# Shorter routing operations, experts sorted before the second token table, and place 0 turned in steps, in a two-layer mixture-of-experts trunk

## What was changed

- Ranking in a group: instead of two 4x4 comparisons with a mask, a sum and a reduction (256 elements each), six comparisons of the pairs, spread among the waits of the group choice, and one reduction over 192 elements.
- The positions stay one too high, and the constant they are compared with starts at 1, so a subtraction goes. A table of one place is read in one operation.
- `sort_experts` moves from behind the gates to between `tokens(l, 0)` and `one_hots(l, 1)`.
- Place 0 is turned in four steps of two transposes; ScalarE and VectorE copy each pair as it comes, and its first product takes the pairs in that order. Place 1 is turned between the second and third step of that product, and table 2 sits ahead of the fourth. The fillers ahead of place 0 go from two to six. `xT_half(1)`, `times_up(0)` and `whole_table(l, 0)` move.
- Stores of h's tiles 2 and 3 and expert 1's gate weights wait for the sort; layer 0's wait of the weights for gather 1 goes; the broadcasts are issued behind gathers 1 and 3.

```diff
             sp ...
-                for t in range(T + 1):
-                    if t < T: ... store h t
-                    if t: ... store xhat t-1
-                if l == 0:
-                    sp.wait_ge(mix_banked, 2 * T)
-                    load_expert(0, 1, 1, parts="g")
-                if l == 0:
-                    sp.wait_ge(xg_in[1], 16)
+                store_h(0)
+                store_h(1)
+                for t in range(T):
+                    store_xhat(t)
                 sp.wait_ge(xhat_stored, 16 * T * (l + 1))
                 sp.wait_ge(logits_ready, 2 * (l + 1))
-                sp.wait_ge(ids_ready, l + 1)
+                sp.wait_ge(sort_ready, 2 * l + 1)
+                if l == 0:
+                    sp.wait_ge(mix_banked, 2 * T)
+                    load_expert(0, 1, 1, parts="g")
+                store_h(2)
+                store_h(3)
             pool ...
                 pool.wait_ge(h_ready, T * (l + 1))
-                load_gate(l, 1)
-                if l: ... nfin
-                if l == 0: ... load_cols(2), load_cols(3), load_gate(1, 0)
...
+                    if e == 1:
+                        load_gate(l, 1)
+                    if l and e == 3: ... nfin
+                    if l == 0 and e == 3: ... load_cols(2), load_cols(3), load_gate(1, 0)
             dve, route(l) ...
-                dve.tensor_tensor(gt4, bj, bi, ALU.is_gt)
-                link(dve.tensor_tensor(eq4, bj, bi, ALU.is_equal))
-                link(dve.tensor_tensor(eqt..., cst[:, C_JLT:C_JLT + 16]..., ALU.mult))
-                link(dve.tensor_tensor(gtt, gtt, eqt, ALU.add))
-                link(dve.tensor_reduce(rank, gtt..., AX.X, ALU.add))
+                dve.tensor_reduce(gm, g3, AX.X, ALU.max).then_inc(link_dve, 1)
+                first_beats(1)
+                linked()
+                dve.tensor_tensor(v3, g3, gm..., ALU.is_equal).then_inc(link_dve, 1)
+                later_beats(1)
+                linked()
...
+                link(dve.tensor_reduce(rank, beat..., AX.X, ALU.add))
                 link(dve.scalar_tensor_tensor(posm, pos3, 1.0, sel3, ALU.add, ALU.mult))
-                link(dve.tensor_scalar(posm, posm, -1.0, None, ALU.add))
                 one_hots(l, 0)
                 tokens(l, 0)
+                link(dve.tensor_copy(cnt, ps2[:, T * E:T * E + E]))
+                if l == 0:
+                    mod_waits(dve, NPC - 1)
+                sort_experts(l)
                 one_hots(l, 1)
                 tokens(l, 1)
             dve, expert_loop(l) ...
-                sort_experts(l)
-                xT_half(0, 0, 0)
+                for s in range(STEPS):
+                    if s % 2 == 0:
+                        step_wait(dve, step_banked, xT_banked, l, s + 1)
+                    k = STEPS + s
+                    step_inc(dve.tensor_scalar(xgT[:, 0, k, :], step_ps(k), ...), step_dve, xT_dve, s)
                 room(l)
-                xT_half(1, 1, 0)
                 by_place(posS, posm)
                 one_hots(l, 2)
+                xT_half(1, 1, 0)
                 one_hots(l, 3)
                 tokens(l, 2)
                 one_hots(l, 4)
                 one_hots(l, 5)
+                times_up(0, 0, 0)
                 sorted_gates(l)
                 tokens_and_gates(l, 0)
-                times_up(0, 0, 0)
             pe ...
-                            if e == 0 and k == 5:
-                                token_table(l, 2)
-                            if e == 1 and k == 4:
+                            if e == 1 and k == 7:
                                 whole_table(l, 0)
...
+                def turn_in_steps():
+                    pe.wait_ge(xg_in[0], 16 * gathers(l, 0))
...
+                    pe.wait_ge(sort_ready, 2 * l + 1)
+                    for s in range(STEPS):
+                        for k in STEP_KS[s]:
+                            ins = pe.transpose(step_ps(k), xg[:, 0, :]...[:, k, :], ident)
+                        step_inc(ins, step_banked, xT_banked, s)
+                def product_in_steps():
+                    pe.wait_ge(gu_in[0], 64 * (l * (E // 4) + 1))
+                    for s in range(STEPS):
+                        if s == 2:
+                            turn_in(1, 1, 0)
+                        if s == 3:
+                            token_table(l, 2)
+                        for k in STEP_KS[s]:
+                            step_wait(pe, ...)
+                            ins = pe.matmul(gu_ps[0]..., xgT[:, 0, k, :], w_gu(0)[:, :, k, :], ...)
+                    ins.then_inc(gu_done, 1)
-                keep_clock(2)
-                turn_in(0, 0, 0)
-                turn_in(1, 1, 0)
-                first_product(0, 0, 0)
+                keep_clock(6)
+                turn_in_steps()
+                product_in_steps()
```

More of the change, by code:

```diff
@@ L73 @@
 ROUNDS = SEQ // P - 1
-C_ID, C_DIST, C_SLOT, C_ONE, C_TOK, C_JLT, C_FST, C_PICK, C_KEY, C_RANK, C_EID, C_HI, C_SEL, C_END = (
-    0, 128, 384, 512, 640, 648, 664, 668, 669, 683, 697, 711, 712, 728)
+STEPS = 4
+STEP_KS = [(0, 1), (4, 5), (2, 3), (6, 7)]
+C_ID, C_DIST, C_SLOT, C_ONE, C_TOK, C_FST, C_PICK, C_KEY, C_RANK, C_EID, C_HI, C_SEL, C_END = (
+    0, 128, 384, 514, 642, 650, 654, 656, 670, 684, 698, 700, 716)
+C_NTH = C_SLOT + 1
 POOL_MAX = 16
@@ L310, in trunk @@
         table_banked, table_ready = sem("table_banked"), sem("table_ready")
-        flag_ready = sem("flag_ready")
-        ids_ready = sem("ids_ready")
+        sort_ready = sem("sort_ready")
         xg_clear = sem("xg_clear")
@@ L321, in trunk @@
         back_banked, back_added = sem("back_banked"), sem("back_added")
-        nfin_in = sem("nfin_in")
+        acc_in = sem("acc_in")
         out_ready, out_stored = sem("out_ready"), sem("out_stored")
@@ L415, in turned_ps, with step_ps, step_wait, step_inc @@
             return psY if isinstance(e, int) and e == 1 else psA
+        def step_ps(k):
+            banks = ((psA[:, 0:512], psA[:, 512:1024]), (ps2[:, :], psY[:, 512:1024]))[k % STEPS // 2]
+            return banks[k // STEPS][:, k % 2 * P:(k % 2 + 1) * P]
+        def step_wait(eng, steps, whole, l, s):
+            if s < STEPS - 1:
+                eng.wait_ge(steps, (STEPS - 1) * l + s + 1)
+            else:
+                eng.wait_ge(whole, turns(l, 0))
+        def step_inc(ins, steps, whole, s):
+            ins.then_inc(steps if s < STEPS - 1 else whole, 1)
         block = ctx.enter_context(nc.Block())
         def overflow_sync(sp, l):
-            sp.wait_ge(flag_ready, l + 1)
+            sp.wait_ge(sort_ready, 2 * l + 2)
             most = sp.value_load(flag[0:1, l:l + 1], min_val=0, max_val=SEQ)
@@ L529, in _, with store_h, store_xhat @@
             for l in range(LAYERS):
-                for t in range(T + 1):
[L532 to L537, removed]
+                def store_h(t):
+                    sp.wait_ge(h_ready, l * T + t + 1)
+                    sp.dma_start(h_dram[l][t * P:(t + 1) * P, :], h[:, t, :]).then_inc(h_stored, 16)
+                def store_xhat(t):
+                    sp.wait_ge(xhat_ready, (2 * l + 1) * T + t + 1)
+                    sp.dma_start(xhat_dram[l][t * P:(t + 1) * P, :], xhat[:, t, :]).then_inc(xhat_stored, 16)
+                store_h(0)
+                store_h(1)
+                for t in range(T):
+                    store_xhat(t)
+                sp.wait_ge(xhat_stored, 16 * T * (l + 1))
+                sp.wait_ge(logits_ready, 2 * (l + 1))
+                sp.wait_ge(sort_ready, 2 * l + 1)
                 if l == 0:
@@ L603, in load_gate @@
                 pool.dma_start(gbc[:, :] if half else gmix[l], mod_dram[l:l + 1, off:off + D].partition_broadcast(P)
-                               .rearrange("p a d -> p (a d)")).then_inc(gbc_in, 16)
+                               .rearrange("p a d -> p (a d)")).then_inc(acc_in if l > half else gbc_in, 16)
             pool.wait_ge(first_read, PAIRS - 1)
@@ L672, in _ @@
                             bounds_check=SEQ - 1, oob_is_err=False).then_inc(xg_in[row_buf(e)], 16)
+                    if e == 1:
+                        load_gate(l, 1)
+                    if l and e == 3:
+                        pool.dma_start(nfin, norm_final.rearrange("(a d) -> a d", a=1).partition_broadcast(P)
+                                       .rearrange("p a d -> p (a d)")).then_inc(acc_in, 16)
+                    if l == 0 and e == 3:
+                        load_cols(2)
+                        load_cols(3)
+                        mod_waits(pool, NPC - 1)
+                        load_gate(1, 0)
                     if e >= 4:
@@ L679, in _ @@
                     pool.wait_ge(y_out[j], 16 * SCATTERS[j] * (l + 1))
-                pool.wait_ge(flag_ready, l + 1)
+                pool.wait_ge(sort_ready, 2 * l + 2)
                 most = pool.value_load(flag[0:1, l:l + 1], min_val=0, max_val=SEQ)
@@ L823, in empty @@
                     act.wait_ge(proj_act, act_before[m + 1])
```

(130 more changed lines are left out.)

34 lines of the change are left out of this document (5 added, 29 removed).

## The program it belongs to

```python
def grouped_moe(h, w_router, b_router, w_gate, w_up, w_down):
    t = h.reshape(b * s, d)                                    # 512 x 1024
    scores = sigmoid(t @ w_router)                             # 16 experts
    biased = (scores + b_router).reshape(-1, 4, 4)             # 4 groups of 4
    best_group = argmax(top_k(biased, 2)[0].sum(-1), -1)
    in_group = best_group[:, None] == arange(4)[None, :]
    masked = where(in_group[:, :, None], biased, -inf).reshape(-1, 16)
    _, idx = top_k(masked, 2)                                  # ties: the lower index
    wts = take_along_axis(scores, idx, axis=-1)
    wts = wts / wts.sum(axis=-1, keepdims=True)
    gates = sum(one_hot(idx, 16) * wts[..., None], axis=1)
    for e in range(16):
        hid = silu(t @ w_gate[e]) * (t @ w_up[e])              # 256 wide
        out = out + gates[:, e:e + 1] * (hid @ w_down[e])
    return out

for layer in range(2):
    h = h + g1 * mix(rms_norm(h, norm_mix) * (1 + sc1) + sh1)
    h = h + g2 * grouped_moe(rms_norm(h, norm_ffn) * (1 + sc2) + sh2, ...)
return rms_norm(h, norm_final)
```

## The kernel as it stood

| | |
|---|---|
| median of 3 runs | 661.55 us (661.39 to 662.57) |
| the profiled execution | 660.03 us, span 658.3 us |
| TensorE (PE) busy | 618.1 us, 94% of the span |
| VectorE (DVE) busy | 352.5 us, 54% |
| ScalarE (ACT) busy | 164.9 us, 25% |
| chain that ended last | PE 81%, DVE 11%, DMA 4%, issue 2% |

### Its profile

The page is one execution under the profiler, slowest core; times in us unless marked ns, Lnnn a source line. Parts: engine busy times, 40 slices in busy tenths (PEclk is TensorE's granted clock), DMA queues, the critical chain, the costliest instruction groups (busy, mean ns, idle before and its releaser), DMA issues.

```text
span 658.3 us, 8101 instructions
## 1 busy us (share of the span) xinstructions
PE 618.1 (94%) x2775; PEld 316.4 (48%) x2775; DVE 352.5 (54%) x704; ACT 164.9 (25%) x413; POOL 89.5 (14%) x77
## 2 busy tenths in 40 slices
PE   4999999999999996899999999999699999999994
PEld 3455544444444443455544454368345554445442
DVE  3206497979997656865423132264796432313216
ACT  5100322323333322212112121142421211212113
POOL 0020000100000104122313211000122121321100
PEclk9999999999999998999999999999899999999998
DMA  8999986798788887799999999583779999999954
GB/s 317 363 363 352 384 300 235 237 382 299 261 308 298 327 292 234 251 407 374 342 350 358 336 338 311 186 320 151 256 247 405 378 354 339 371 346 332 320 166 166
DMA packets 68327, 203.37 MB, mean 309 GB/s; under 512 B 9449, under 2 KB 18781, under 8 KB 68284
## 3 DMA queue, kind: packets, MB, share of 16 engines
q1 hardware_dynamic: 58980, 183.63, 75.2%
q0 software_dynamic: 8656, 18.49, 11.3%
q10 hardware_dynamic: 648, 0.71, 0.3%
HBM read 189.90 MB, written 22.59 MB: 323 GB/s over the span
## 4 chain that ended last, share of the span: by engine, by line
PE 81%; DVE 11%; DMA 4%; issue 2%; ACT 1%; ACTq 0%; DVEq 0%; POOLq 0%
PE ps L1945 18%; PE psY L1763 12%; PE psY L1981 10%; PE ps L1934 7%; PE psY L1823 4%; PE psY L1976 4%; PE psA L1919 3%; PE psY L1665 2%; PE psA L1665 2%; PE psA L1823 2%; DVE acc L991 2%; PE ps L2030 2%; DMA work<-xhat_dram,work 1%; PE ps L1638 1%; PE ps L1682 1%
## 5 line engine op out<-in xcount | busy, mean ns | idle before, releaser
L1945 PE MATMUL ps<-ring,work 128*128 128x512 f32 x288 | 128.0, 595 | 0.0
L991 DVE SCALAR_TENSOR_TENSOR acc<-adaw,cond,acc 128x1024 f32<-128x1024 f32 x70 | 89.9, 1285 | 9.4 <-DMA adaw<-in_w_ada_dram 7.5
L1945 PEld LDWEIGHTS ps<-ring,work 128*128 128x128 f32 x288 | 53.9, 190 | 65.7 <-issue 65.7
L1763 PE MATMUL psY<-xu,ring 128*128 128x512 f32 x192 | 85.3, 598 | 0.0
L1449 DVE TENSOR_TENSOR work<-work,ps 128x256 f32<-128x256 f32 (+1 forms) x32 | 11.9, 372 | 128.3 <-ACT work L894 106.2
L894 ACT ACTIVATE work<-ps 128x256 f32<-128x256 f32 (+1 forms) x32 | 11.0, 344 | 232.9 <-PE ps L1945 164.6
L1981 PE MATMUL psY<-ring,work 128*128 128x512 f32 x144 | 64.8, 592 | 0.0
L1763 PEld LDWEIGHTS psY<-xu,ring 128*128 128x128 f32 x192 | 35.6, 190 | 43.6 <-issue 43.4
L656 POOL DMA_INDIRECT h_dram<-work x20 | 33.1, 1656 | 153.2 <-DVE work L1482 75.7
L1482 DVE SCALAR_TENSOR_TENSOR work<-psY,work,gbc 128x512 f32<-128x512 f32 x40 | 28.2, 747 | 33.2 <-PE psY L1981 33.2
L887 ACT ACTIVATE work<-psA,modc,scl 128x128 f32<-128x128 f32 x96 | 36.1, 456 | 36.3 <-PE psA L1919 36.3
(11 more groups left out here) (274 smaller groups left out, 748.5 us busy)
## 6 DMA issues: line engine op xcount, KB each, us to landing
adaw<-in_w_ada_dram SPq DMA_DIRECT2D x84, 512.0 KB, 5.4
ring<-in_w_gate_dram SPq DMA_DIRECT2D x48, 512.0 KB, 8.7
ring<-in_w_up_dram SPq DMA_DIRECT2D x48, 512.0 KB, 16.1
ring<-in_w_down_dram SPq DMA_DIRECT2D x48, 512.0 KB, 11.4
xu<-in_w_gate_dram SPq DMA_DIRECT2D x16, 512.0 KB, 8.6
xu<-in_w_up_dram SPq DMA_DIRECT2D x16, 512.0 KB, 16.1
xu<-in_w_down_dram SPq DMA_DIRECT2D x16, 512.0 KB, 15.1
work<-in_w_ada_dram SPq DMA_DIRECT2D x12, 512.0 KB, 9.9
```

What stands on the lines that cost most here:

```text
L991: dve.scalar_tensor_tensor(total, adaw[:, n % ABUF, :], cond[:, k:k + 1], total if k else brow[:, :], ALU.mult, ALU.add).then_inc(mac_step, 1)
L1763: ins = pe.matmul(bank, wt, uT[:, k, :], start=(k == 0), stop=(k == KD - 1))
L1945: ins = pe.matmul(gu_ps[j % 2][:, :].rearrange("p (a f) -> p a f", a=2), xgT[:, col_buf(e), k, :], w_gu(j % 4)[:, :, k, :], start=(k == 0) ...
```

## Measured

New time over old: 1.0131, so slower.

The changed kernel takes 670.0 us (median of 4 runs, 667.81 to 671.17), the kernel before 661.47 us (4 runs). The ratio is 1.0131, 95% interval 1.0103 to 1.0158: 7 to 10 us slower, 8.5 by the medians. The profiled execution of the changed kernel took 671.17 us, the slowest of its four, and its span is 669.4 us; with 658.3 us before, the traces differ by 11.1 us, more than the medians do.

What follows compares the result with a forecast made beforehand. TensorE was taken as the limit once the expert loop is under way; about +1 us in layer 0 and up to +2.5 us in layer 1, together +2, gave 663.4 us, range 659.3 to 666.5.

Steps and rivals of the forecast that it cites:

- Shorter routing: Each layer's routing: comparisons and sum save 1.6 us, dropped subtraction and one-step token copy 0.4; gather 0 starts about 2 us earlier.
- The sort ahead of table 1 gives them back there: Routing: the 2.2 us sort, moved ahead of table 1, returns the 2 us; table 1's product stays near 260.9.
- Six fillers outlast gather 0: Ahead of place 0: twelve filler records take 5.6 us at full clock; turning starts about 266.5, though rows land near 262.7.
- Gather 2 as the limit: Place 2's rows: VectorE's share of place 0 begins 0.9 us later, so does gather 2, whose 9.12 us end in TensorE's wait.
- Gather 1 meets the weights, without slack: Place 1's rows: gather 1 now also meets the weights and has no slack; no separate size given.
- The strongest other way: Shorter idle keeps full clock, gather 2 lands in 6 to 7 us, overlap and earlier gather pay: 659.0 us; faster given 0.2.

## Afterwards

### Why the prediction had the direction right and the size wrong

The prediction was 663.4 us, at most 666.5; the kernel takes 670.0 us. It said slower, from more fillers and later gathers. Of the 11.1 us between the traces, 5.2 lie at the end of layer 0, waits for weights and half clock behind them, which were not in the sum. That is the main cause of the miss. Another 5.5 lie in the two routing stretches, from the first fillers of the routing to place 2's first product, where the sum had 2, at most 3.5.

**The missing term: the moved transfers.** The prediction took TensorE as the limit once the expert loop is under way, and followed the moved transfers only as far as gather 1; for the loop they stood at nothing. The change takes 3 MB (two tiles of h, one expert's gate weights, two broadcasts) and some loads of 4-byte elements from ahead of the sort and puts them into the first 35 us of layer 0's stream of weights. That stream keeps the engines 0.94 to 1.03 busy for 140 us, and what is put in front comes out at its end: TensorE waits 0.84 and 2.39 us for up weights some 150 us later, and runs the next product partly at half clock (5.35 us for 3.79). The stretch is 183.0 us for 177.9. With every transfer put back and the six fillers kept it was 177.9 us again and the kernel took 665.9 us, ratio 1.0084; the kernel before with nothing but the transfers moved, and the weights' wait for gather 1 taken out, took 669.9 us, ratio 1.0127, against 1.0131 for the whole change. In the kernel before the end of layer 0 shows no wait for weights; the warning was the transfer share near 1.0 through the whole loop.

The size of this term hangs on the rest. With two fillers ahead of place 0 instead of six and the transfers left where the change put them, the kernel took 663.9 us, ratio 1.0050, and the stretch was 178.9 us; with the transfers put back as well it took 666.1 us, ratio 1.0102. So the moved transfers cost time beside six fillers and in the kernel before, and save some beside two.

The Trainium skill ("DMA: Bandwidth & Descriptors", "Issuing engines are not separate DMA queues") says that transfers of all issuing engines share the same 16 engines and interleave. By that rule a broadcast issued from GpSimd takes its time from the weights issued from SyncE, and the trace agrees: with GpSimd's share of the transfers put ahead alone, SyncE's queue moved 1.60 MB between 288 and 292 us instead of 0.68, and the waits for weights went.

**Shorter routing: right.** Forecast 2 us earlier indices for gather 0; measured 2.06.

**The sort ahead of table 1 gives them back there: right.** Table 1's product comes 8.3 us after the routing starts, 8.4 before.

**Six fillers outlast gather 0: right, but mis-sized.** Forecast 5.6 us for twelve records at full clock, and up to 2.5 us of loss in layer 1. They took 6.86 and 8.39 us (7.96 to 8.35 in the other kernels with six fillers), because the granted clock was 0.50 when they began: TensorE had run only a few short products and idled between them, 1.6 us just ahead. VectorE's share of place 0 began 2.1 us later in layer 0, not 0.9. Layer 1's routing stretch grew by 3.7 us, from 37.0 to 40.7; in the changed kernel with two fillers and nothing else altered it was 36.7 us. The Trainium skill ("TensorE: Matmul & The Clock Gate", "Part 1: The HAM clock gate (the "warmup" mystery)") calls the throttled state the default, which activity releases. By that rule fillers behind idle time pay the half clock themselves, and the trace agrees (8.39 us for 12 records in layer 1, where 5.6 would do at full clock).

**Gather 2 as the limit: wrong for the changed kernel.** The prediction let its 9.12 us begin later and end in TensorE's wait. It did begin 2.1 us later, but it took 8.0 us, and TensorE was late too: the rows landed as TensorE came to them, and its weight load waited 0.15 us, in layer 1 0.32. With the transfers put back and six fillers it took 9.2 us and TensorE waited 1.24 us, as the prediction had it. What waited in the changed kernel was place 2's first product, 0.69 and 0.49 us, for VectorE. The whole table had moved behind seven of eight tiles of place 1's product, and VectorE reads it, makes one-hots of 2.36 us and copies a broadcast before it can scale place 2's tiles.

**Gather 1 meets the weights, without slack: right, and it decides layer 0.** In the kernel before its rows arrive 4.6 us after GpSimd takes it up; in the changed kernel, with the weights on the way, they land after 10.0 us, just as TensorE comes to them. With two fillers it is 9.6 us, and TensorE waits for it. So in layer 0 fewer fillers gained nothing in the routing stretch: 40.3 us against 39.1. The early sort is what puts the weights there: with the transfers moved in the kernel before and its wait of the weights for gather 1 taken out, but the sort late, gather 1 took 4.6 us. No run kept the weights back for gather 1 under the new order.

**The strongest other way**, 659 us by a full clock and a faster gather 2, rested on a clock that wasn't granted (0.50 between 258.7 and 263.7 us) and on a gather 2 of 6 to 7 us, where 8.0 was measured.

What stays open: why, with two fillers, the weights landed about 2 us sooner at the end of layer 0, though their transfers were the same (the stretch was 4.1 us shorter; a product back at full clock is 1.5 of it); how the 1.8 us of layer 0's routing stretch divide; what turning place 0 in steps is worth, which was not measured alone; and 1.3 us ahead of the routing, where traces of these kernels differ by up to 2.2 us.

### What to carry to other kernels

A transfer moved out of the way of a gather isn't gone. If a stream follows that keeps the transfer engines full, its bytes can come out as a wait at the stream's end, here 150 us later: sum the stream to its last consumer before moving anything into it. Fillers are TensorE work in program order, and behind idle time they began at half clock here: price them so, and against the arrival of the data they wait for. Costs that lean on one another don't add: undoing the fillers alone gave 663.9 us, undoing the transfers alone 665.9, and undoing both 666.1. Try each alone and both together before naming a price.

### What the runs showed of the hardware

- Full transfer engines don't mean a full rate. For 4 us, while the column loads and the second broadcast were under way, they were full and moved 248 GB/s; with these issued earlier, 409 GB/s. The Trainium skill ("DMA: Bandwidth & Descriptors", "Specifications") gives 512 bytes as the smallest transfer at line rate. The trace doesn't bear that out as the cause here: the slow 4 us have 144 packets under 512 bytes, but the 4 us ahead of them have 179 and moved 371 GB/s.
- A gather of 128 rows of 4 KB took 4.6 us with the transfer engines 0.30 busy (262.4 to 267.4 us, kernel before), and 9.6 us beside a full stream (share 1.02, two fillers).
- An idle of 1.9 and 2.7 us ahead of place 0, with two fillers and the transfers early, left the next eight records of the product at 4.45 and 4.81 us instead of 3.67. In layer 0 the fillers had run at half clock and the granted clock was still 0.50 as the product began; in layer 1 it was 0.61.
